# A two-layer decoder trunk: attention steps grouped by pairs of heads, and the joins of the stages reordered

**Profiler page.** One profiled execution on the slowest core, in us unless ns is written; L12 is line 12 of the kernel. 1 busy time (PEld: TensorE's weight loads), 2 busy tenths in 40 slices (PEclk: granted clock), 3 DMA queues, 4 the chain that ended last, 5 costly groups with the idle time before them and its releaser, 6 DMA issues.

```text
span 1576.7 us, 21509 instructions
## 1 busy us (share of the span) xinstructions
PE 1542.1 (98%) x7174; PEld 1197.2 (76%) x7174; DVE 1259.4 (80%) x1593; ACT 1027.9 (65%) x1273; POOL 21.7 (1%) x44
## 2 busy tenths in 40 slices
PE   7999999999999999999999999999999999999996
PEld 6777788888777887777777777777777777777774
DVE  5668655445667889899889989989989989989996
ACT  4454544444456467777777777777777777777774
POOL 0010000000010100000000000000000000000000
PEclk9999999999999999999999999999999999999999
DMA  8333555555333259989999989989999988999991
GB/s 352 128 114 107 184 179 177 183 185 187 134 128 113 103 219 378 349 342 373 352 347 354 361 325 360 371 327 354 367 336 347 370 331 343 362 355 344 365 368 63
DMA packets 61388, 435.10 MB, mean 276 GB/s; under 512 B 7188, under 2 KB 7316, under 8 KB 8852
## 3 DMA queue, kind: packets, MB, share of 16 engines
q1 hardware_dynamic: 61044, 433.34, 73.1%
q0 software_dynamic: 288, 1.05, 0.2%
HBM read 433.31 MB, written 1.05 MB: 275 GB/s over the span
## 4 chain that ended last, share of the span: by engine, by line
PE 90%; DVE 6%; issue 2%; ACT 1%; DMA 0%; DVEq 0%; SPq 0%; ACTq 0%
PE bank L1268 26%; PE bank L1269 26%; PE bank L1270 26%; DVE w_lo L382 2%; PE bank L1571 2%; PE bank L1477 2%; PE bank L1582 1%; PE bank L1434 1%; PE bank L1436 1%; PE bank L1435 1%; ACT w_hi L377 1%; PE bank L1353 1%; PE bank L1352 1%; PE bank L1366 1%; PE bank L1304 1%
## 5 line engine op out<-in xcount | busy, mean ns | idle before, releaser
L382 DVE TENSOR_TENSOR w_lo<-raw,w_hi 128x1024 fp32r<-128x1024 f32 x820 | 986.4, 1223 | 211.3 <-ACT w_hi L377 201.9
L377 ACT CAST w_hi<-raw 128x1024 fp32r<-128x1024 f32 x820 | 854.8, 1051 | 390.0 <-PE bank L1270 385.3
L1268 PE MATMUL bank<-w_hi,hT_hi 128*112 128x512 f32 (+1 forms) x1312 | 530.1, 404 | 6.5 <-DVE w_lo L382 3.6
L1269 PE MATMUL bank<-w_lo,hT_hi 128*112 128x512 f32 (+1 forms) x1312 | 521.4, 397 | 0.0
L1270 PE MATMUL bank<-w_hi,hT_lo 128*112 128x512 f32 (+1 forms) x1312 | 520.5, 397 | 0.0
L1268 PEld LDWEIGHTS bank<-w_hi,hT_hi 128*112 128x112 f32 (+1 forms) x1312 | 236.9, 181 | 77.1 <-issue 6.2
L1270 PEld LDWEIGHTS bank<-w_hi,hT_lo 128*112 128x112 f32 (+1 forms) x1312 | 236.6, 180 | 70.8
L1269 PEld LDWEIGHTS bank<-w_lo,hT_hi 128*112 128x112 f32 (+1 forms) x1312 | 236.9, 181 | 64.7
L1268 PE MATMUL bank<-w_hi,hidT_hi 128*112 128x512 f32 (+1 forms) x560 | 222.6, 398 | 1.4 <-DVE hidT_lo L1043 1.4
L1270 PE MATMUL bank<-w_hi,hidT_lo 128*112 128x512 f32 (+1 forms) x560 | 220.6, 394 | 0.0
L1269 PE MATMUL bank<-w_lo,hidT_hi 128*112 128x512 f32 (+1 forms) x560 | 220.5, 394 | 0.0
(11 more groups left out here) (187 smaller groups left out, 837.2 us busy)
## 6 DMA issues: line engine op xcount, KB each, us to landing
raw<-in_l_experts SPq DMA_DIRECT2D x336, 1024.0 KB, 4.9
raw<-in_l_ffn SPq DMA_DIRECT2D x42, 1024.0 KB, 4.8
raw<-in_l_mix SPq DMA_DIRECT2D x31, 1024.0 KB, 4.9
const<-in_const SPq DMA_DIRECT2D x1, 1104.5 KB, 12.6
x_res<-in_x SPq DMA_DIRECT2D x2, 512.0 KB, 5.1
raw<-in_l_mix SPq DMA_DIRECT2D x2, 512.0 KB, 6.4
out<-raw SPq DMA_DIRECT2D x4, 256.0 KB, 2.5
gain<-in_l_norm_ffn POOLq DMA_DIRECT2D x1, 512.0 KB, 4.5
```

The costliest lines, as they stand in the source:

```text
L377: act.copy(w_hi[:, m % CUT_SLOTS, :], raw_half(m)).then_inc(hi_done, 1)
L382: dve.tensor_tensor(w_lo[:, m % CUT_SLOTS, :], raw_half(m), w_hi[:, m % CUT_SLOTS, :].bitcast(F32), ALU.subtract).then_inc(cut_done, 1)
L1268: pe.matmul(out, a_hi, hi, start=first, stop=False)
L1269: pe.matmul(out, a_hi, lo, start=False, stop=False)
```

**Timings so far.**

| | before |
|---|---|
| median of 3 runs | 1574.51 us (1573.8 to 1575.71) |
| profiled execution: its own time | 1578.75 us |
| profiled execution: span | 1576.7 us |
| PE (TensorE) busy | 1542.1 us, 98% |
| DVE (VectorE) busy | 1259.4 us, 80% |
| ACT (ScalarE) busy | 1027.9 us, 65% |
| POOL (GpSimd) busy | 21.7 us, 1% |
| mean granted clock of PE | 0.989 |
| PE's share of the chain that ended last | 90%, DVE 6%, issue 2%, ACT 1% |

**Task.**

```python
def rmsnorm(x, g):
    xf = x.astype(jnp.float32)
    y = xf * lax.rsqrt(jnp.mean(xf * xf, axis=-1, keepdims=True) + EPS)
    return (y * g.astype(jnp.float32)).astype(x.dtype)
...
def hybrid_mixer(h, w_in, b_f, mix_gain, w_out, cos, sin):
...
    proj = h @ w_in
    qkv = proj[..., :3 * MIX_WIDTH].reshape(B, S, 3, N_HEADS, HEAD_DIM).transpose(2, 0, 3, 1, 4)
...
    f_logit = proj[..., 3 * MIX_WIDTH:].astype(jnp.float32) + b_f.astype(jnp.float32)
    log_f = jax.nn.log_sigmoid(f_logit).transpose(0, 2, 1)
    o_a = forgetting_attention(q[:, :H_FOX], k[:, :H_FOX], v[:, :H_FOX], log_f)
    q_r = partial_rope(q[:, H_FOX:], cos, sin)
    k_r = partial_rope(k[:, H_FOX:], cos, sin)
    o_b = moba_attention(q_r[:, :H_MOBA], k_r[:, :H_MOBA], v[:, H_FOX:H_FOX + H_MOBA])
    o_c = dilated_attention(q_r[:, H_MOBA:], k_r[:, H_MOBA:], v[:, H_FOX + H_MOBA:])
...
    ya = rmsnorm(o_a.transpose(0, 2, 1, 3).reshape(B, S, wa), mix_gain[:wa])
    yb = rmsnorm(o_b.transpose(0, 2, 1, 3).reshape(B, S, wb), mix_gain[wa:wa + wb])
    yc = rmsnorm(o_c.transpose(0, 2, 1, 3).reshape(B, S, H_DIL * HEAD_DIM), mix_gain[wa + wb:])
    return jnp.concatenate([ya, yb, yc], axis=-1) @ w_out

def swiglu(h, w1, w3, w2):
    return (jax.nn.silu(h @ w1) * (h @ w3)) @ w2
...
    for i in range(DEPTH):
        g_mix, w_in, b_f, mix_gain, w_out = mix_params[i]
        x = x + hybrid_mixer(rmsnorm(x, g_mix), w_in, b_f, mix_gain, w_out, cos, sin)
        h = rmsnorm(x, ffn_norms[i])
        x = x + (swiglu(h, *ffn_params[i]) if i % 2 == 0 else moe_swiglu(h, *ffn_params[i]))
    return rmsnorm(x, final_norm)
```

**Modification.** In STEPS the steps of heads 0 to 7 are taken two heads at a time, mostly behind the last half of a projection block, and the forget logits come one half tile later. The MoBA unit of the output projection (unit 2) does its first two chunks for both row tiles before the third. In the dense SwiGLU the second half of x is turned between the two halves of the first tile instead of behind it, and around the router it is turned one product earlier, with fewer filler matmuls. The product of x and the gain for the gather moves from GpSimd to VectorE in four pieces, and the clearing of the expert outputs from VectorE to GpSimd. In the last expert the last product finishes one column half before the other, so that the first can be copied out meanwhile. The final norm's steps on VectorE are split into halves and interleaved, and the first group's root on VectorE comes behind the last projection step. The last copies of the turned hidden values of each SwiGLU come one cut earlier. The amount of arithmetic stays the same but for the filler matmuls.

```diff
@@ -94,13 +94,15 @@
...
-STEPS = {1: [("forget", 0)], 3: [("turn_forget", 0)], 5: [("bias", 0), ("turn", 0)], 6: [("scores", 0)], 7: [("scores", 1)],
-         8: [("probs", 0), ("scores", 2)], 9: [("probs", 1), ("scores", 3), ("values", 0)],
-         10: [("probs", 2), ("values", 1)], 11: [("probs", 3), ("values", 2)], 12: [("values", 3)],
-         13: [("turn", 1)], 14: [("scores", 4)], 15: [("scores", 5), ("probs", 4)],
-         16: [("scores", 6), ("probs", 5), ("values", 4)], 17: [("scores", 7), ("probs", 6), ("values", 5)],
-         18: [("turn", 2), ("probs", 7), ("values", 6)], 19: [("scores", 8), ("scores", 9), ("values", 7)],
-         20: [("probs", 8), ("probs", 9), ("scores", 10), ("scores", 11)],
+STEPS = {2: [("forget", 0)], 3: [("turn_forget", 0)], 5: [("bias", 0), ("turn", 0)],
+         7: [("scores", 0), ("scores", 1)],
+         9: [("probs", 0), ("probs", 1), ("scores", 2), ("scores", 3)],
+         11: [("probs", 2), ("probs", 3), ("values", 0), ("values", 1)], 12: [("values", 2), ("values", 3)],
+         13: [("turn", 1)], 15: [("scores", 4), ("scores", 5)],
+         17: [("probs", 4), ("probs", 5), ("scores", 6), ("scores", 7)],
+         18: [("turn", 2), ("values", 4), ("values", 5)],
+         19: [("probs", 6), ("probs", 7), ("scores", 8), ("scores", 9)],
+         20: [("values", 6), ("values", 7), ("probs", 8), ("probs", 9), ("scores", 10), ("scores", 11)],
          21: [("turn", 3), ("probs", 10), ("probs", 11)], 22: [("scores", 12), ("scores", 13)],
@@ -332,7 +335,7 @@
...
         mult_before_cut = {2 * (up_tile(g) + 4) + CUT_SLOTS - 1: g for g in range(NG)}
-        hid_before_cut = {2 * (up_tile(g + 1) + 1 if g + 1 < NG else down_tile(g) - 1) + CUT_SLOTS: g
+        hid_before_cut = {2 * (up_tile(g + 1) + 1 if g + 1 < NG else down_tile(g) - 1) + CUT_SLOTS - (g + 1 == NG): g
                           for g in range(NG)}
@@ -409,6 +412,14 @@
...
             return e + NE * pass_no
+        def clear_expert_outputs(eng):
+            eng.memset(spread[:, :].bitcast(F32), 0.0).then_inc(spread_ready, 1)
+            for half in range(2):
+                cols = slice(half * 512, (half + 1) * 512)
+                eng.memset(y_hi[:, cols].bitcast(F32), 0.0).then_inc(y_hi_done, 1)
+                eng.memset(y_lo[:, cols].bitcast(F32), 0.0).then_inc(y_done, 1)
@@ -489,13 +500,11 @@
...
-            pool.wait_ge(rstd_ready, 9)
+            pool.wait_ge(var_ready, 9)
             pool.dma_start(gain[:, :], a["l1_norm_ffn"].partition_broadcast(P)).then_inc(gain_in, 16)
-            pool.wait_ge(gain_in, 16)
-            pool.wait_ge(unit_added, 24)
-            for t in range(TT):
-                pool.tensor_tensor(h[:, t, :], x[:, t, :], gain[:, :], ALU.mult).then_inc(h_ready, 1)
-            pool.wait_ge(h_ready, TT)
+            pool.wait_ge(hT_done, 4 * 4 + 4)
+            clear_expert_outputs(pool)
+            pool.wait_ge(h_ready, 2 * TT)
             pool.dma_start(gain[:, :], a["final_norm"].partition_broadcast(P)).then_inc(gain_in, 16)
@@ -655,9 +664,9 @@
...
             act.wait_ge(rstd_ready, 10)
-            act.wait_ge(h_ready, TT)
-            for cols in (slice(0, WIDE), slice(WIDE, D)):
+            for half, cols in enumerate((slice(0, WIDE), slice(WIDE, D))):
                 for t in range(TT):
+                    act.wait_ge(h_ready, TT * half + t + 1)
                     act.activation(h[:, t, cols], h[:, t, cols], ACT.Copy, scale=rstd_x[:, t:t + 1]
@@ -685,8 +694,11 @@
...
-                act.wait_ge(half_used, 2 * (FFN0[1] + PER_FFN) + per_trip(trip, 2 * PER_FFN))
                 for half in range(2):
+                    if last and half == 0:
+                        act.wait_ge(y_bank_done, pass_no + 1)
+                    else:
+                        act.wait_ge(half_used, 2 * (FFN0[1] + PER_FFN) + per_trip(trip, 2 * PER_FFN))
                     act.copy(y_hi[0:CAP, half * 512:(half + 1) * 512], bank[6 + half][0:CAP, :]).then_inc(y_hi_done, 1)
@@ -759,6 +771,11 @@
...
+            def gained(t, half):
+                cols = slice(half * WIDE, (half + 1) * WIDE)
+                dve.tensor_tensor(h[:, t, cols], x[:, t, cols], await_gain(0)[:, cols], ALU.mult).then_inc(h_ready, 1)
             def sum_squares(t, link):
@@ -766,21 +783,29 @@
...
                 g = await_gain(1)
-                for t in range(TT):
-                    link(dve.tensor_tensor(final[:, t, :], x[:, t, :], g, ALU.mult))
+                def with_gain(t, half):
+                    cols = slice(half * WIDE, (half + 1) * WIDE)
+                    link(dve.tensor_tensor(final[:, t, cols], x[:, t, cols], g[:, cols], ALU.mult))
+                def mean_square(t):
                     dve.wait_ge(squares_done, TT * pass_no + t + 1)
                     dve.tensor_scalar(ss[:, t:t + 1], ss[:, t:t + 1], EPS, None, ALU.add).then_inc(var_ready, 1)
-                for t in range(TT):
-                    dve.wait_ge(root_ready, 11 + TT * pass_no + t)
-                    r, n = rstd_x[:, t:t + 1], newton[:, t:t + 1]
-                    link(dve.tensor_tensor(n, r, r, ALU.mult))
-                    link(dve.tensor_tensor(n, n, ss[:, t:t + 1], ALU.mult))
-                    link(dve.tensor_scalar(n, n, -0.5, 1.5, ALU.mult, ALU.add))
-                    dve.tensor_tensor(r, r, n, ALU.mult).then_inc(rstd_ready, 1)
-                    dve.wait_ge(rstd_ready, 11 + TT * pass_no + t)
+                def scaled(t):
+                    inverse_root(10 + TT * pass_no + t, rstd_x[:, t:t + 1], link, ss[:, t:t + 1])
                     cols = slice(WIDE, 2 * WIDE)
-                    dve.tensor_scalar(final[:, t, cols], final[:, t, cols], r, None, ALU.mult
+                    dve.tensor_scalar(final[:, t, cols], final[:, t, cols], rstd_x[:, t:t + 1], None, ALU.mult
                                       ).then_inc(out_by_dve, 1)
+                with_gain(0, 0)
+                mean_square(0)
+                with_gain(0, 1)
+                with_gain(1, 0)
+                mean_square(1)
+                scaled(0)
+                with_gain(1, 1)
+                scaled(1)
@@ -949,9 +974,6 @@
...
                         sum_outputs(0)
-                    if s == 23:
-                        group_root(0)
-                        copy_transposed(3 * layer + 1, (0,))
                     if s == 6:
@@ -971,7 +993,9 @@
...
                         dve.tensor_scalar(dst, src, rstd_x[:, 1:2], None, ALU.mult).then_inc(proj_by_dve, 1)
-                    if s == 1:
+                    if s == 23:
+                        copy_transposed(3 * layer + 1, (0,))
+                    if s == 2:
                         forget_logits()
@@ -987,6 +1011,7 @@
...
                 f0 = 2 * FFN0[layer]
+                group_root(0)
                 weight(14)
@@ -1014,6 +1039,10 @@
...
                 add_unit(4, 1)
+                if layer:
+                    dve.wait_ge(unit_added, 22)
+                    gained(0, 0)
+                    gained(1, 0)
                 add_unit(5, 0)
@@ -1073,6 +1102,7 @@
...
             sum_squares(0, link)
+            gained(0, 1)
             dve.wait_ge(square_by_act, 1)
@@ -1094,6 +1124,7 @@
...
             dve.tensor_tensor(dz, dz, rstd_x, ALU.mult).then_inc(top_ready, 1)
+            gained(1, 1)
             dve.wait_ge(pos_done, 1)
@@ -1125,12 +1156,8 @@
...
-                dve.memset(spread[:, :].bitcast(F32), 0.0).then_inc(spread_ready, 1)
-                for half in range(2):
-                    cols = slice(half * 512, (half + 1) * 512)
-                    dve.memset(y_hi[:, cols].bitcast(F32), 0.0).then_inc(y_hi_done, 1)
-                    dve.memset(y_lo[:, cols].bitcast(F32), 0.0).then_inc(y_done, 1)
                 if pass_no:
+                    clear_expert_outputs(dve)
                     for m in range(CUT_SLOTS):
@@ -1280,13 +1307,15 @@
...
-            def d_product(n, half, a_hi, a_lo, banks, trip=0, stage=None, width=P):
+            def d_product(n, half, a_hi, a_lo, banks, trip=0, stage=None, width=P, between=None):
...
                     half_product(m, half * KT + u * (KT // 2), a_hi, a_lo, banks, trip, width)
+                    if between and u == 0:
+                        between()
@@ -1415,13 +1444,13 @@
...
                         transpose_o(layer, 0)
-                def unit(u, t):
+                def unit(u, t, part=slice(0, 3)):
                     g, c = UNITS[u]
-                    if u >= 2:
+                    if u >= 2 and part.start == 0:
                         pe.wait_ge(unit_added, 12 * layer + 2 * (u - 2) + t + 1)
                     chunks = UNIT_CHUNKS[g]
-                    for k in chunks:
+                    for k in chunks[part]:
                         at = W_OUT_BLOCKS.index((c, k))
@@ -1436,7 +1465,8 @@
...
                             ins.then_inc(half_used, 1)
-                    ins.then_inc(half_used if (u, t) == (5, 1) else unit_done, 1)
```

(34 more changed lines are left out.)

**Predicted.** TensorE, busy 98% of the span, was taken to bound the kernel. Pairing 5, waits 2, end 2, router 1 and forget logits 1 sum to 11 us: 1574.5 - 11 = 1563.5 us, range 1558 to 1569.

**After the run.** Run time went down by 1.2%.

The changed kernel takes 1557.8 us (median of 4 runs, 1555.42 to 1558.63) against 1574.15 us before (1572.84 to 1575.71). The ratio is 0.9882 with an interval of 0.9867 to 0.9897, so it is about 1.2% faster. The forecast was 1563.5 us with 1558 to 1569: the direction was right, the gain was 16.4 us by the medians and not 11. The ratio has its interval at 16 to 21 us, with 18.6 us in the middle; the medians are at its lower end.

A forecast was written before the change was run, and what follows sets the result against it.

The forecast's parts named there:

- The pairing: Scores of heads 0 to 7 in each layer: taking two heads together makes the second nearly free; 5 us counted.
- the first sum of about 8 us: Head scores: four pairs joined per layer, 8 x 0.84 = 6.7 us, plus 1 to 2 us from about ten fewer wide/small changes.
- the discount to 5 us: Mixers: VectorE and ScalarE get two heads at once and may be late for turning block 2; 5 us, not 8.
- the experts were untouched but for the end: Experts, 985 us: claimed untouched by the change except at the end.
- The waits of the MoBA unit and of the dense SwiGLU: MoBA unit's third-chunk wait, 2.1 us over both layers, and first dense tiles' 1.5 us wait for turned x; 2 of 3.6 us.
- The router: Before the router: a 2.20 us VectorE instruction during GpSimd's product; moving that product to VectorE returns 1 us.
- The end: Kernel end: TensorE's 1.5 us wait for the expert output's low part, and about half a microsecond of final norm; 2 us.
- The forget logits: Start waits: later forget logits should fill about 1 us of them.

**Why the forecast had the direction right and the size wrong.**

The main cause of the gain is that TensorE takes the scores of two heads side by side. A head of width 64 uses half of its rows; an even and an odd head in adjacent instructions use both halves. One head held TensorE for 0.84 us of the chain, and two together hold it for 0.86. With the new table of steps alone the kernel was 8.0 us faster, and with the old table put back the changed kernel lost 7.6 of the 18.6 us that it gains by the same ratios. With the same steps in the same half tiles, but one head's probabilities turned between the scores of a pair, it took 1563.39 us, which is 5.5 us slower, from six such places of 0.98 us, 0.83 us of it the scores. The table joins eight pairs; at 0.83 us each that is an estimate of 6.6 us. So most of the table's worth is the neighbourhood and not the lower number of changes between wide and small products. The Trainium skill (TensorE: Matmul & The Clock Gate, "Part 3: Packing small matmuls — row/col tiling") has small matmuls that use different tiles of the array run at once, and a weight load overlap a running matmul only where the row group is another. The trace agrees, with 0.86 us for two heads against 0.84 for one.

**The pairing (the forecast counted 5 us).** The mechanism was right, and so was the first sum of about 8 us, 6.7 us for the second heads and 1 to 2 us for fewer changes. The step that failed is the discount to 5 us, for VectorE and ScalarE being late with two heads at once. VectorE did take something back: TensorE's wait for the weighted probabilities rose from 1.6 to 3.1 us. That is 1.5 us and not 3. From the biases of the forgetting heads on, which come just ahead of the first scores, the trace with the new table alone gains 3.3 us in each mixer, 6.7 us in all; with the 1.5 us that is 8.2. The table as a whole, which also moves the forget logits, measured 7.6 to 8.0 us.

**A term that was not counted (about 3 us).** The second step that failed: the forecast said the experts were untouched but for the end, and so put them at nothing. The diff moves the last group's copies of turned hidden values one weight cut earlier, in every expert. Before, VectorE made two cuts of 1.2 us ahead of the low part, and TensorE's stream broke for 0.46 us in each of seven experts. With that one edit put back the kernel took 1561.08 us, 2.7 us more, and its experts were 3.24 us longer in the trace. The time alone isn't clear of noise; the trace is. The row was in the waits of before, 1.4 us over seven times, and its cost was over twice what it listed.

**The waits of the MoBA unit and of the dense SwiGLU (2 us counted).** The trace gives 0.5 us in each mixer between unit 0 and unit 3, and 2.4 us at the start of the dense SwiGLU: there the wait of 1.48 us for the turned x went, and a second one, 0.40 us for a low part of weights behind it. That is 3.4 us. With the first group's root placed later on VectorE, a wait of 0.9 us of TensorE ahead of unit 0 is gone from each mixer; this is read from the traces and wasn't run alone. The forecast didn't have it.

**The router (1 us counted).** With the old order and GpSimd's product put back the kernel lost 2.2 us. Two traces in which the clock didn't fall give 1.5 us up to the end of the gather: from the end of the units the changed kernel gains 18.84 - 13.76 = 5.08 us on the trace of before, and the kernel before with only the new table, which has the old router stretch, gains 12.23 - 8.63 = 3.60 us. Another 0.9 us lies behind the gather: where VectorE clears the expert outputs, TensorE waits 0.9 us for it ahead of the first expert product. That is so in both kernels with the old stretch in whose traces the clock was at half speed there for 3.4 us or not at all. In the trace of before, with 10.2 us at half speed, TensorE comes later and the wait isn't there. The forecast left this out. A VectorE instruction of two numbers per row lasted 2.20 us while GpSimd multiplied, and ended within 0.03 us of GpSimd's first piece; it takes 0.16 us once GpSimd is idle. The Trainium skill (SBUF — State Buffer, "SBUF: two separate sides") says that VectorE and GpSimd share one pair of ports and that the loser waits for the whole instruction. The trace agrees, with 2.20 us against 0.16. The page has this for VectorE instructions in a two-port mode or with two inputs in SBUF. That this instruction was one of them is not shown by a run.

**The end (2 us counted).** In the traces the last product's new order gave 0.9 us, and the interleaved final norm 0.25 us; neither was run alone. The norm saves little because its VectorE work still runs as one line of about 5 us ahead of the last scaling.

**The forget logits (1 us counted).** In the trace with the new table alone the stretches ahead of the biases are 1.8 and 0.2 us shorter. But with the forget logits alone put back the kernel took 1556.39 us, no slower. The wait of 0.8 us came back in the first mixer, but the granted clock fell at other places, and the second mixer ran 1.4 us shorter. Whether their later place gains anything stays open.

The forecast's errors thus have one sign but for the end and the forget logits: a discount without a row behind it, two waits not looked up in the diff, and VectorE's clearing left out. The trace's parts of the change add up to about 20.6 us: 8.6 for the table, 1.8 for the root, 1.0 and 2.4 for the unit and the dense start, 1.5 and 0.9 for the router stretch, 3.24 for the copies, 0.9 and 0.25 at the end. The interval of the ratio, 0.9867 to 0.9897, is 16 to 21 us. The profiled executions differ by 23.2 us. Only the earlier one had the clock at half speed around the router, which cost it 3.6 us up to the end of the gather and spared it the 0.9 us of waiting for the clearing, 2.7 us in all.

**What to carry to other kernels.**

Attention heads of width 64 should meet TensorE in even and odd pairs with nothing in between; read the chain for a pair and a single before costing it. A loop's small wait can cost more than its listed idle time (0.46 us for 0.20 here), times the trips: look up every wait row's line in the diff. A discount for another engine being late needs that engine's idle time beside it.

**What the runs showed of the hardware.**

- Around the router the granted clock was 0.5 for 10.2 us in the trace of before, with the old table put back, with the hidden copies put back and with the scores apart, for 3.4 us with the router stretch put back, and not at all in the other three. Both orders of the stretch are on either side, so the fall isn't bound to the order. It costs about 3.6 us: from the last product of the units to the last of the gather the new order takes 13.7 us without it, and 17.4 us with it, the hidden copies put back.
- Two heads' scores took 0.86 us together and 0.84 + 0.85 us when 0.48 us of full-height turning stood between them.
- TensorE's stream of wide products runs at 0.23 us each. A listed idle of 0.20 us broke it by 0.46 us.
- A VectorE instruction of two columns took 2.20 us while GpSimd multiplied a 128 x 1024 tile, and 0.16 us else. In each of the three traces with GpSimd's product it ended within 0.03 us of the first piece of it.
